# Page numbers fetched in small groups, the first norm done by rows, and the first small loads issued by GpSimd, in a one-core hybrid layer

## The diff under test

1. **Pages.** `past_rows_in` is called once per sample b, behind `load(6 + b)`, each time with four `value_load`s and four 4 KB transfers. `first_keys` now waits for the exponentials instead of the scores.
2. **The first norm by rows.** Each token tile has a semaphore of its own. ACT squares it with a running sum per row and takes the root; DVE takes the reciprocal and scales the rows in place. PE transposes the scaled tile; ACT rounds straight from PSUM with the gain as scale, and DVE forms `a_lo` straight from PSUM. The transposes of k tile k+2 stand between the products of `pair_by_tile`. Squares by DVE, mean products, `xT0`, `hn0` and POOL's part in this norm are gone.
3. **Small transfers.** ACT issues only the 128 columns of the identity. POOL issues all others and the rest of `cst`, ahead of its first two `lo`.
4. **Waits.** ACT's wait for `tok_out` moves from step 4 to the first two `gc` jobs. `n_in`, `conv_rows_in`, `f_rows_in` and `p_rows_in` become one semaphore, `late_rows_in`; `conv_out` joins `outs`. DVE waits for `outs` at memory step 6. All local buffers get new offsets.

```diff
-            def past_rows_in():
-                sp.wait_ge(past_in, 32)
-                for j in range(NBATCH * PAGES):
-                    page.append(sp.value_load(pages[0:1, j:j + 1], min_val=0, max_val=NPHYS - 1))
-                sp.wait_ge(tok_out, 16 * TB)
-                for b in range(NBATCH):
-                    for j in range(PAGES):
-                        sp.dma_start(lpast[:, b, j, :], ...).then_inc(lpast_in, 16)
+            def past_rows_in(b):
+                if b == 0:
+                    sp.wait_ge(past_in, 32)
+                for j in range(PAGES):
+                    page.append(sp.value_load(pages[0:1, b * PAGES + j:b * PAGES + j + 1], min_val=0, max_val=NPHYS - 1))
+                for j in range(PAGES):
+                    sp.dma_start(lpast[:, b, j, :], ...).then_inc(lpast_in, 16)
+
+            def first_keys():
+                sp.wait_ge(tok_out, 16 * TB)
                 sp.wait_ge(qblk_ready, AH + 1)
-                sp.wait_ge(scores_done, 4 * AH)
+                sp.wait_ge(exp_done, 4 * AH)
...
-                if step == 33:
-                    past_rows_in()
...
+                if 6 <= c < 6 + NBATCH:
+                    past_rows_in(c - 6)
...
+            (POOL, after its memsets)
+            for r0, c0, n in ((BA, COL_A, 12), (BM, COL_M, 12), (BO, COL_MO, 4), (BC, COL_C, 12), (BG, COL_G, 24)):
+                pool.dma_start(rows1[r0:r0 + n, :], ...).then_inc(rows_in, 16)
+            ...
+            for r0, c0, n in ((0, COL_AF, 8), (32, COL_MI, 4), (64, COL_MF, 4)):
+                pool.dma_start(ws[:, :, r0:r0 + n], w_in[:, :, c0:c0 + n]).then_inc(gates_in, 16)
+            ...
+            pool.dma_start(cst[:, P:ncst], d["cst"][:, P:ncst]).then_inc(cst_in, 16)
+            lo(0)
+            lo(1)
             pool.wait_ge(wshi_ready, 1)
             pool.tensor_tensor(ws_lo[:], ws[:], ws_hi[:].bitcast(F32), ALU.subtract).then_inc(ws_ready, 1)
...
+            act.dma_start(cst[:, 0:P], d["cst"][:, 0:P]).then_inc(ident_in, 16)
+            act.wait_ge(consts_ready, 4)
+            for b in range(TB):
+                rows = TS if b == QB else P
+                act.wait_ge(x_in[b], 16)
+                act.activation(squares[0:rows], xs[0:rows, b, :], ACT.Square, accum_out=ssq[0:rows, b:b + 1]).then_inc(act_step, 1)
+                act.wait_ge(act_step, b + 1)
+                act.activation(dev[0:rows, b:b + 1], ssq[0:rows, b:b + 1], ACT.Sqrt, bias=eps_c[0:rows], scale=1.0 / D).then_inc(std_ready, 1)
...
             hi(0)
             hi(1)
-            act.wait_ge(consts_ready, 4)
-            deviation(0)
-            norm_split(0, hn0)
+            act.wait_ge(cols_ready, 2)
+            for k in range(KD):
+                s = 4 + 2 * (k % 2)
+                gain = cols1[:, GMIX + k:GMIX + k + 1]
+                act.wait_ge(xt_done, k + 1)
+                act.activation(a_hi[:, k, 0:TP], psum[:, s, :], ACT.Copy, scale=gain)
+                act.activation(a_hi[:, k, TP:T], psum[:, s + 1, 0:TS], ACT.Copy, scale=gain).then_inc(ahi_ready, 1)
+            act.wait_ge(gates_in, 96)
+            act.activation(ws_hi[:], ws[:], ACT.Copy).then_inc(wshi_ready, 1)
...
+            (PE)
+            pe.wait_ge(ident_in, 16)
+            pe.wait_ge(rows_in, 16 * 13)
+            ...                                     # transposes of rows1 and rows2
+            pe.wait_ge(xn_ready, TB)
+            def token_columns(k):
+                s = 4 + 2 * (k % 2)
+                if k >= 2:
+                    pe.wait_ge(a_ready, k - 1)
+                ...                                 # five transposes of k tile k, then xt_done
+            token_columns(0)
+            token_columns(1)
...
-            pair_by_tile(0, a_ready, lambda k: k + 1)
+            pair_by_tile(0, a_ready, lambda k: k + 1, lambda k: token_columns(k + 2) if k + 2 < KD else None)
...
+            (DVE)
+            for b in range(TB):
+                rows = TS if b == QB else P
+                dve.wait_ge(std_ready, b + 1)
+                link(dve.reciprocal(inv[0:rows, b:b + 1], dev[0:rows, b:b + 1]))
+                dve.tensor_scalar(xs[0:rows, b, :], xs[0:rows, b, :], inv[0:rows, b:b + 1], None, ALU.mult).then_inc(xn_ready, 1)
...
+                dve.scalar_tensor_tensor(a_lo[:, k, 0:TP], psum[:, s, :], gain, a_hi[:, k, 0:TP].bitcast(F32), ALU.mult, ALU.subtract)
...
                 elif kind == "gc":
                     if i >= 2:
                         evicted(act, c - 3)
+                    else:
+                        act.wait_ge(tok_out, 16 * TB)
...
-                    if t == 0:
-                        act.wait_ge(tok_out, 16 * TB)
```

More of the change, by code:

```diff
@@ new lines @@
+    "hs_s": 15104, "c_st": 53248, "c_t": 51200, "k_own": 10976, "n0": 6304, "cp_st": 38912, "np_st": 49152,
+    "qn": 16128, "num": 9952, "den": 28672, "sig_o": 29696, "ym_hi": 19456, "mg_hi": 105920, "xs2": 56000,
+    "xT": 32960, "sq": 51392, "hn": 56000, "f_rows": 9920, "f_cols": 6912, "f_last": 8320, "hid_hi": 67616,
+    "hid_lo": 90656, "u_f": 65216, "y_f": 0, "s_f": 28352, "p_rows": 21184, "p_hi": 2304, "p_lo": 60608,
+    "f_out": 65216, "gate_p": 28352, "emb": 9920, "y_t": 76480, "y_rows": 0, "cumb0": 33216, "cumb1": 25024,
@@ L165 @@
+    "sc": 70080, "squares": 544, "ssq": 0, "dev": 4672, "inv": 4640,
 }
@@ L357, in seqs @@
             return x.rearrange("p (b t) -> p b t", b=NBATCH)
-        cst_in, rows_in, gates_in, x_in = sem("cst_in"), sem("rows_in"), sem("gates_in"), sem("x_in")
+        ident_in, cst_in, rows_in, gates_in = sem("ident_in"), sem("cst_in"), sem("rows_in"), sem("gates_in")
+        x_in = [sem(f"x_in{b}") for b in range(TB)]
         past_in, zeroed = sem("past_in"), sem("zeroed")
@@ L580, in _, with lo @@
         def _(pool):
+            def lo(c):
+                if c < NJ:
+                    kt = depth(c)
+                    pool.wait_ge(hi_ready, c + 1)
+                    pool.tensor_tensor(w_lo[:, c % 3, 0:kt, :], raw[:, c % 3, 0:kt, :], w_hi[:, c % 2, 0:kt, :].bitcast(F32),
+                                       ALU.subtract).then_inc(lo_ready, 1)
             pool.memset(ws[:], 0.0).then_inc(zeroed, 1)
@@ L958, in _ @@
                 if c == JF - 1:
-                    act.wait_ge(conv_out, 32)
+                    act.wait_ge(outs, 16 * (2 * TB + 7))
                     deviation(1)
@@ L1054, in half, with pair_by_tile @@
                     last.then_inc(gemm_done, 1)
-            def pair_by_tile(c, arrived, each):
+            def pair_by_tile(c, arrived, each, then=None):
                 xhi, xlo = operands(c)
@@ L1072, in pair_by_tile @@
                             last.then_inc(gemm_done, 1)
+                    if then:
+                        then(k)
             def forget_rows():
@@ L1288, in memory @@
                 if r == 22:
-                    pe.wait_ge(n_in, 16)
+                    pe.wait_ge(late_rows_in, 32)
                     pe.wait_ge(hstd_ready, MH)
@@ L1440, in link, with add_square, norm @@
                 dve.wait_ge(dve_step, links[0])
+            def add_square(number, k, xk):
+                if k == 0:
+                    link(dve.memset(sq[:, 1, :], 0.0))
+                dve.tensor_tensor(sq[:, 0, :], xk, xk, ALU.mult).then_inc(sq_ready, 1)
+                dve.wait_ge(sq_ready, k * 2 + (2 * KD * (number - 1) + 1))
+                dve.tensor_tensor(sq[:, 1, :], sq[:, 1, :], sq[:, 0, :], ALU.add).then_inc(sq_ready, 1)
+                dve.wait_ge(sq_ready, k * 2 + (2 * KD * (number - 1) + 2))
+            def norm(number, gain, rows, x):
+                dve.wait_ge(std_ready, TB + number)
+                link(dve.reciprocal(rstd[:], rstd[:]))
+                for k in range(KD):
+                    dve.wait_ge(a_ready, KD * number + k - 1)
+                    dve.scalar_tensor_tensor(rows[:, k % 2, :], x[:, k, :], cols1[:, gain + k:gain + k + 1], rstd[:],
+                                             ALU.mult, ALU.mult).then_inc(hn_ready, 1)
+            for b in range(TB):
[3 more added lines that the diff above has]
+                dve.tensor_scalar(xs[0:rows, b, :], xs[0:rows, b, :], inv[0:rows, b:b + 1], None, ALU.mult).then_inc(xn_ready, 1)
             dve.wait_ge(cols_done, 1)
[L1443 removed]
+            link(dve.tensor_copy(cols1[:], psum[:, 0, 0:ROWS1]))
             dve.tensor_scalar(cols1[:, BO:BO + WT], cols1[:, BO:BO + WT], 0.5, None, ALU.mult)
```

200 lines of the change are left out of this document (74 added, 126 removed).

## The program it belongs to

```python
def _rmsnorm(x, g):
    y = xf * lax.rsqrt(jnp.mean(xf * xf, axis=-1, keepdims=True) + EPS)
    return (y * g.astype(jnp.float32)).astype(x.dtype)

def _layer(x, pe, prm, past):
    h = _rmsnorm(x, g_mix)
    z = h @ w_in + b_in            # q, k, v, forget and input gates, conv branch, three output gates
    ...                            # A: attention with forget gates; samples read a paged cache
    ...                            # B: mLSTM memory;  C: short gated convolution
    merged = (sigmoid(ga) * (ya @ w_oa) + sigmoid(gm) * (ym @ w_om) + sigmoid(gc) * yc)
    x = x + merged @ w_o
    ...                            # conv feed-forward, embedding with gate, final norm
```

## The kernel as it stood

| what | value |
|---|---|
| time, median of 3 runs | 1555.36 us |
| profiled execution: time, span | 1548.66 us, 1546.9 us |
| PE, PE weight load | 1384.6 us (90%), 1230.6 us (80%) |
| DVE, ACT, POOL | 641.2, 419.7, 492.4 us (41%, 27%, 32%) |
| DMA | 118.46 MB, mean 77 GB/s |
| mean granted clock of TensorE | 0.943 |

### Profiler output for the unedited kernel

The page is one execution under the profiler, slowest core; times in us unless marked ns, Lnnn a source line. Parts: engine busy times, 40 slices in busy tenths (PEclk is TensorE's granted clock), DMA queues, the critical chain, the costliest instruction groups (busy, mean ns, idle before and its releaser), DMA issues.

```text
span 1546.9 us, 21555 instructions
## 1 busy us (share of the span) xinstructions
PE 1384.6 (90%) x9099; PEld 1230.6 (80%) x9099; DVE 641.2 (41%) x845; ACT 419.7 (27%) x725; POOL 492.4 (32%) x279
## 2 busy tenths in 40 slices
PE   4799899894799999889989698799999999999794
PEld 2698777673567677688888698699999999999794
DVE  2400065430010010227637246677751774275665
ACT  2224333331222222232332231132221222122331
POOL 2333154332222211123232233353343333334540
PEclk9899899997899999889999899899999999999897
DMA  5177633241477564152364633222222222223122
GB/s 135 17 81 69 103 54 43 39 48 17 102 154 150 90 105 86 29 53 43 49 116 75 108 70 95 63 58 86 87 84 83 82 82 83 82 62 89 55 69 67
DMA packets 198077, 118.46 MB, mean 77 GB/s; under 512 B 13377, under 2 KB 186697, under 8 KB 197820
## 3 DMA queue, kind: packets, MB, share of 16 engines
q1 hardware_dynamic: 194326, 115.81, 38.8%
q10 hardware_dynamic: 3656, 1.29, 0.4%
HBM read 109.72 MB, written 7.35 MB: 76 GB/s over the span
## 4 chain that ended last, share of the span: by engine, by line
PE 78%; DMA 6%; DVE 6%; SPq 3%; ACT 2%; issue 2%; POOL 2%; ACTq 1%; DVEq 0%
PE psum L1047 20%; PE psum L1048 19%; PE psum L1052 19%; DMA raw<-in_w_in 4%; PE psum L1213 2%; PE psum L1168 2%; DVE hn L1468 1%; PE psum L1134 1%; POOL a_lo L602 1%; PE psum L1116 1%; PE psum L1159 1%; SPq L479 1%; SPq L483 1%; PE psum L1228 1%; PE psum L1082 1%
## 5 line engine op out<-in xcount | busy, mean ns | idle before, releaser
L595 POOL TENSOR_TENSOR w_lo<-raw,w_hi 128x1024 fp32r<-128x1024 f32 (+3 forms) x180 | 396.5, 2204 | 908.1 <-ACT w_hi L716 908.1
L1047 PE MATMUL psum<-a_hi,w_hi 128*128 128x288 f32 x1760 | 495.9, 307 | 16.4 <-ACT gateM L721 7.7
L1048 PE MATMUL psum<-a_lo,w_hi 128*128 128x288 f32 x1760 | 483.1, 300 | 0.0
L1047 PEld LDWEIGHTS psum<-a_hi,w_hi 128*128 128x128 f32 x1760 | 338.8, 193 | 42.0 <-issue 22.5
L1048 PEld LDWEIGHTS psum<-a_lo,w_hi 128*128 128x128 f32 x1760 | 339.6, 193 | 2.0 <-issue 1.9
L716 ACT ACTIVATE w_hi<-raw 128x1024 fp32r<-128x1024 f32 (+3 forms) x180 | 173.2, 963 | 535.6 <-PE psum L1052 340.8
L1052 PE MATMUL psum<-a_hi,w_lo 128*128 128x288 f32 x1760 | 271.0, 296 | 0.0
L1052 PEld LDWEIGHTS psum<-a_hi,w_lo 128*128 128x128 f32 x1760 | 247.9, 190 | 0.1
L1047 PE MATMUL psum<-hid_hi,w_hi 128*128 128x288 f32 x352 | 96.1, 299 | 2.8 <-ACT w_hi L716 2.8
L1048 PE MATMUL psum<-hid_lo,w_hi 128*128 128x288 f32 x352 | 95.7, 297 | 0.0
L1724 DVE TENSOR_TENSOR xT<-psum,xT 128x576 f32<-128x576 f32 x32 | 24.3, 758 | 123.6 <-PE psum L1052 111.4
(11 more groups left out here) (386 smaller groups left out, 1933.8 us busy)
## 6 DMA issues: line engine op xcount, KB each, us to landing
raw<-in_w_in SPq DMA_DIRECT2D x64, 512.0 KB, 8.5
raw<-in_w_up SPq DMA_DIRECT2D x44, 512.0 KB, 3.8
kp<-in_cache_k SPq DMA_DIRECT2D x32, 256.0 KB, 7.5
vp<-in_cache_v SPq DMA_DIRECT2D x32, 256.0 KB, 5.3
raw<-in_w_down SPq DMA_DIRECT2D x16, 512.0 KB, 4.0
xs<-in_x_prompt SPq DMA_DIRECT2D x8, 512.0 KB, 9.7
raw<-in_w_o SPq DMA_DIRECT2D x8, 512.0 KB, 4.1
raw<-in_w_ple_gate SPq DMA_DIRECT2D x8, 512.0 KB, 4.0
```

Source lines behind the costliest of these rows:

```text
L595: pool.tensor_tensor(w_lo[:, c % 3, 0:kt, :], raw[:, c % 3, 0:kt, :], w_hi[:, c % 2, 0:kt, :].bitcast(F32), ALU.subtract).then_inc(lo_read ...
L1047: pe.matmul(dst, w_hi[:, slot, k, :], xhi[:, at_tile[k], cols], start=(k == 0), stop=False)
L1048: pe.matmul(dst, w_hi[:, slot, k, :], xlo[:, at_tile[k], cols], start=False, stop=False)
```

## Expected

PE was busy 90% of the span, so gains had to come from its gaps. Page numbers 31, token stores 8 and start 15.4 made 54.4 us off the 1555.36 median: 1501 us, range 1492 to 1510, widened to 1482 to 1520.

## Measured

New time over old: 0.9615, so faster.

The kernel after takes 1495.44 us (median of 4 runs, 1491.0 to 1501.19) beside 1556.13 for the kernel before in the same session (4 runs, 1552.92 to 1557.47): a ratio of 0.9615, 95% interval 0.9574 to 0.9656. The forecast was 1501 us. The profiled execution took 1491.0 us, its span 1488.9 where before has 1546.9; 58.0 us went.

A forecast was written before the change was run, and what follows sets the result against it.

The forecast's parts named there:

- Page numbers: PE's hole at 365 us, behind SP's lump of page-number loads and issues, goes: 31 us gained, 24 to 32.
- rivals 3 and 4: Spread page fetch: 3, weights drift late, 1508 us, chance 0.10; 4, all four issues block, 1575 us, 0.03.
- Token stores: First exponential after the token stores: moving ACT's wait to job 24 gains 8 us, from 5 to 9.3.
- that load 3 us later still: Weight load SP issues behind its 15 token stores comes 3 us later: low end of that term, 5 us gained.
- Start: Kernel start up to the pair's end: first product at 38.1 instead of 55.65 us, 15.4 us gained, 0 to 31.
- Between them, the means: Start: POOL's 22 issues taken midway between both bounds, 30.4 us, ending at 32.4 us.
- low bound: Start: POOL's issues as quick as ACT's unblocked ones, 15.0 us, ending at 17.0; first product at 22.7 us.
- if POOL's issues end before 20: Start: stated sign that the forecast is wrong, POOL's issues ending before 20 us (or after 45).
- rival 2: Start: POOL's queue is as quick as ACT's, start gives 31 us, 70 in all, 1485 us; chance 0.11.
- The pair: First pair of weight tiles in the start: 18.2 us instead of 16.0, 2.2 us longer.
- Rivals 1, 4 and 5: 1: POOL's start queue slow, 1516 us, 0.15; 4: page issues block, 1575, 0.03; 5: start table reloads, 1501, within forecast's 0.55.
- Nothing after the hole: Rest of the kernel: merged semaphores, the moved wait for small stores and new offsets cost nothing.

## Looking back

### Why the forecast was nearly right, step by step

The sum said 54.4 us, the span shows 58.0. The forecast was 5.6 us above the median, and that it is so near is in part luck: two errors of size in it go against each other. With the stores alone put right it would have said 1506, with the start alone 1489.

- **Page numbers: right.** Term 31, of which 24 to 32 was the range; measured 31.0, then 2.8 back at the first keys, as the prediction allowed for in words but not in the sum. Undoing it alone costs 28.5. The spread fetch costs nothing at four a job, and the cliff of rivals 3 and 4 is real at eight.
- **Token stores: the term was mis-sized,** 8 against 2.6. The step that failed is "that load 3 us later still" as the worst case. I let the load behind the stores hold job 17 by 1 us; but its tile lands 26.8 to 27.2 us after the load ahead of it goes out, in before (169.95 to 196.72), in after (143.92 to 170.87) and with the wait put back, whatever ACT does. ACT reaches its rounding so much sooner that the wait only moves, from the exponential to `w_hi` (10.72 us), and job 17 isn't the first to want it: the rounding and the remainder stand ahead of `probs` on GpSimd, and PE waits 6.25 us there. The experiment on the wait alone gives 1.1 to 2.6, and spreading the stores 8.4 more: the price lay in SP's order, not in ACT's wait.
- **Start: the term was mis-sized,** 15.4 against 27.7. The step that failed is "Between them, the means", 30.4 us for GpSimd's 22 issues; they took 14.4 (1.91 to 16.3), below the low bound of 15.0, and by the prediction's own sign ("if POOL's issues end before 20") this part was wrong. The speed of GpSimd in arithmetic said nothing about its issues, and the blocked issue of ACT was no bound for it either. The mechanism is rival 2's. The low bound gave 22.7 us for the first product, and it came at 23.67, because weight tile 1's landing had become the last strand. I had given it 0.11, too little: the middle of a wide range was no likelier than its ends. Two smaller sizes were off without effect: DVE scaled 1024 in 0.76 us, not 1.4, and a remainder took GpSimd 2.33, not 2.8. The 2.8 of before had DVE's squares beside it, which took 0.76 there when alone and up to 2.9 beside GpSimd's subtractions.
- **The pair: mis-sized,** 2.2 us longer by the forecast, 20.1 against 16.0 or 4.1 by the trace. In the chain tile follows tile by 2.43 us (27.95, 30.38, 32.80 and on); twelve products are 1.60 of that, so a group of five transposes costs 0.83 us, not 0.55, and six groups 1.7 more than forecast. PE is busy all the while, 16.11 of 16.30 us from 27.7 on: it is its own work, and no wait.
- **Rivals 1, 4 and 5 fell.** ACT loaded tables twice in the start, 1.28 us each, not ten times.
- **Nothing after the hole:** 1.0 us over 1122, as said. Not foreseen is the loss of 1.6 us between `c_rows` and `out_v_p`. It lies from 110 to 143 us, where the granted clock of after is 0.79; in the second execution of after it is 0.84, and the way takes 85.7 us there, as in before. The other kernels took one of these two times also (85.7 or 87.4, but for the one with eight page numbers a job), always 85.7 with a granted clock of 0.84 in these 33 us and 87.4 with 0.79, and before has 0.84. It is the clock, then, and not the change; what decides between the two levels' shares stays open. Busy time by stretch, the first and the second execution of after:

```profile
110.00:143.00 33.00, 33.00 (x170) 25.60 (x169) 0.00 (x0) 13.46 (x23) 7.17 (x3) 0.79 0.55 45
```

```profile
110.00:143.00 33.00, 33.00 (x183) 26.07 (x182) 0.00 (x0) 13.76 (x24) 7.17 (x3) 0.84 0.55 46
```

Open too: why the rate of the DMA engines falls after 8 us. The weight tiles come in smaller pieces than the tokens; that this is the reason was not tried.

### What to carry to other kernels

A wait taken from one engine is worth what the next wait leaves of it: before pricing it, move the queue behind it by hand and ask which transfer is still issued at the old time. Long runs of issues belong between the loads in blocks shorter than one job, and the limit is sharp: four cost nothing but left SP no more than 0.2 us in two of the eight jobs, eight cost 12 us. Where several strands meet, as at the first product, a gain on one ends at the next within a microsecond or two; weigh all of them before building the second and third step. And where two engines hold each other up, a tile that lands a few tenths of a us earlier can go with 3 to 5 us more: take more than one profile before you explain a difference of that size.

### What the runs showed of the hardware

- An issue of a small transfer cost GpSimd 0.50 to 0.57 us (0.79 and 0.87 beside DVE's scales), and one of 1024 pieces 0.9 to 1.06, while the DMA engines were 0.95 to 1.09 busy; ACT's issues of the same pieces blocked for 10.62 us in three.
- A DVE instruction on 128x4 or 128x24 elements takes 0.16 us alone and up to 2.34 beside POOL's subtraction (in four kernels; each ended together with one of POOL's), one on 128x64 0.28 and 2.42. The Trainium skill (SBUF — State Buffer, the section "SBUF: two separate sides") has the two share a port pair that one holds for a whole instruction while the other blocks; the traces agree.
- In the start, 4 KB token rows moved at 363 GB/s, and the mix behind them at 160, at the same busy share; a token block issued behind one weight tile landed 13.1 us after its issue and one behind two after 19.2; ahead of them all the median was 5.5.
